# A two-layer encoder on eight cores: x loaded in quarters, the right half of a down product on pairs of halves, the end on two engines

## The diff under test

It has four parts. (1) x is loaded in 256-column quarters instead of 512-column halves, the identity (`first`) is issued behind the first quarter of two row tiles, the first weight tile lands in two halves on two queues and is split in halves; the order of splits and sums of squares in the first projections is moved, tile 4's split comes after the first norm, and the fillers there are 24 and 5 in place of 20. (2) The right half of layer 1's down product (columns 512 to 1023) uses split tiles and split activations (`hid1`, made by ScalarE and VectorE) in three fp32r matmuls; where tiles are split is given by a table, `SPLIT_AT`. (3) The residual rows are added into the two down banks by an identity matmul each (`residual`), in place of VectorE additions behind the product, and the fillers ahead of the last gate transpose are 10 in place of 18. (4) At the end the sums of squares read the banks, and the two halves of the output are scaled on ScalarE and VectorE and stored from two queues.

```diff
--- before.py
+++ after.py
@@ -51,6 +51,8 @@
 CHUNK = 4
 PR_SLOTS = 4
 SPLIT_AHEAD = 7
+SPLIT_AT = {1: (1, 2, 3, 4, 5, 6, 7, 8, 9, 9), 5: (1, 2, 3, 4, 10, 11, 12)}
+SPLIT_AT.update({m: (1, 2, 3, 4, 5, 6, 9, 10, 11, 12) for m in (2, 3, 4)})
 TURN_LATER = 6
 BY_ROWS = ((0, "A", 0), (1, "A", 2), (1, "B1", 1))
 IN_SLOTS, W_SLOTS = 4, 4
@@ -234,7 +236,7 @@
     sums = [[("square", l, "mix", t, c)] for c in range(2) for t in range(NT)]
     first = qkv_items(l, [("A", c) for c in range(3)])
     for k in range(KD):
-        items += turns(l, "mix", k, k + 1) + sums[k]
+        items += turns(l, "mix", k, k + 1) + (sums[k - 1] if k else []) + (sums[k] if k == KD - 1 else [])
         if k:
             items += flat(first[2 * k - 2:2 * k])
     second, third = qkv_items(l, [("B0", c) for c in range(3)]), qkv_items(l, [("B1", c) for c in range(3)])
@@ -372,12 +374,15 @@
             if m < chunks - 1:
                 items += up[:-1] + [("turn", l, "g", m), ("gate", l, m)] + up[-1:] + [("evac", l, m, 1)]
                 items += down[:1] + [("gelu", l, m)] + down[1:3] + [("turn", l, "u", m), ("hid1", l, m)] + down[3:]
+                items += [("hid1_low", l, m)]
             else:
-                items += up[:1] + [("turn", l, "g", m), ("gate", l, m)] + up[1:] + [("evac", l, m, 1), ("gelu", l, m)]
-                items += down[:2] + [("turn", l, "u", m), ("hid1", l, m)] + down[2:]
+                items += up[:1] + [("residual", l, 0), ("residual", l, 1)]
+                items += [("turn", l, "g", m), ("gate", l, m)] + up[1:] + [("evac", l, m, 1), ("gelu", l, m)]
+                items += down[:2] + [("turn", l, "u", m), ("hid1", l, m), ("hid1_low", l, m)] + down[2:]
         else:
             for c in range(2):
-                items += [x for x in down if x[3] == c] + [("add", l, "down", c, OWN), ("square", l, "final", OWN, c)]
+                items += [x for x in down if x[3] == c] + [("square", l, "final", OWN, c)]
+                items += [("gained", l)] if c == 0 else []
     return items + [("rstd", l, "final")]
 
 
@@ -451,7 +456,7 @@
 
     if it[0] == "score":
         return it[2] == "X" or it[3] % 2 == 0
-    return it[0] in ("turn", "values", "value", "pick") or tile_of(it) is not None
+    return it[0] in ("turn", "values", "value", "pick", "residual") or tile_of(it) is not None
 
 
 def sums_of(it):
@@ -491,16 +496,7 @@
 
 def direct(tile):
 
-    return tile[0] == 1 and tile[1] == "w_down"
-
-
-def split_place(tile):
-
-    l, name, k0, nk, (_, c0, c1) = tile
-    u, m = c0 // FF, c0 % FF // (CHUNK * P)
-    q = u * (KD // nk) + k0 // nk
-    late = q >= 6 and m < 5
-    return m, q, q + (4 if late and m > 1 else 1)
+    return tile[0] == 1 and tile[1] == "w_down" and tile[4][1] == 0
 
 
 def split_engines(tile, j):
@@ -516,7 +512,7 @@
 
 NEXT = None
 WARM = {
-    ("turn", 0, "mix", 0): (20, 3), ("turn", 0, "qk", "A", 0, 1): (6, NEXT),
+    ("turn", 0, "mix", 0): (24, 3), ("qkv", 0, "A", 0, 0, 0): (5, 3), ("turn", 0, "qk", "A", 0, 1): (6, NEXT),
     ("turn", 0, "out", 0): (3, NEXT), ("lin", 0, "outa", 0, 0, 0): (3, NEXT), ("turn", 0, "out", 3): (3, NEXT),
     ("lin", 0, "outa", 0, 0, 3): (3, NEXT), ("lin", 0, "cob", 0, 0, 0): (3, NEXT),
     ("turn", 1, "qk", "B0", 1, 1): (3, NEXT), ("qkv", 1, "B1", 1, 0, 1): (9, 3), ("turn", 1, "mem", 0, 0): (6, NEXT),
@@ -524,7 +520,7 @@
     ("turn", 1, "heads", "B1", 0): (5, NEXT), ("turn", 1, "out", 4): (14, NEXT), ("score", 1, "X", 0): (8, NEXT),
     ("value", 1, "X", 2): (4, NEXT), ("lin", 1, "coa", 0, 4, 0): (3, NEXT), ("turn", 1, "ox", 2): (6, NEXT),
     ("lin", 1, "cob", 0, 4, 0): (3, NEXT), ("gu1", 1, 0, 0, 0): (8, 5), ("turn", 1, "g", 0): (4, 0),
-    ("turn", 1, "g", 1): (6, 0), ("turn", 1, "g", 5): (18, 0),
+    ("turn", 1, "g", 1): (6, 0), ("turn", 1, "g", 5): (10, 0),
 }
 
 
@@ -560,10 +556,12 @@
         self.grow_in = next(self.tile_index[tile_of(it)] for it in items if it[:4] == ("qkv", 1, "B0", 2)) + IN_SLOTS
         attended = items[:items.index(("values", 1, "B1", 0))]
         self.grow_w = sum(ends_tile(it) for it in attended) + W_SLOTS
-        chunk_first = {}
-        for i, t in enumerate(self.tiles):
-            if t[:2] == (1, "w_gu"):
-                chunk_first.setdefault(split_place(t)[0], i)
+        chunk_first = {it[2]: self.tile_index[tile_of(it)] for it in items if it[:2] == ("gu1", 1) and it[3:] == (0, 0)}
+        place = {}
+        for m, at in SPLIT_AT.items():
+            own = [i for i in self.split_tiles if chunk_first[m] <= i < chunk_first.get(m + 1, len(self.tiles))]
+            assert len(own) == len(at)
+            place.update({i: chunk_first[m - 1] + n for i, n in zip(own, at)})
 
         after = {}
         for i in self.split_tiles:
@@ -574,12 +572,11 @@
             elif i >= self.grow_w + W_MORE:
 
                 last = max(last, i - SPLIT_AHEAD)
-                if self.tiles[i][:2] == (1, "w_gu") and split_place(self.tiles[i])[0]:
-                    m, _, place = split_place(self.tiles[i])
-                    assert self.before_split(i) <= chunk_first[m - 1] + place
-                    last = chunk_first[m - 1] + place
+                if i in place:
+                    assert self.before_split(i) <= place[i]
+                    last = place[i]
             after.setdefault(last, []).extend(("part", 0, i, s) for s in range(2))
-        self.items = after["start"][:2]
+        self.items = after["start"][:1]
         ended = told = 0
         for it in items:
             if it in WARM:
@@ -587,10 +584,12 @@
             self.items.append(it)
             if it[:3] == ("turn", 0, "mix") and it[3] in (1, 3, 5):
 
-                self.items += after["start"][it[3] + 1:it[3] + 3]
+                self.items += {1: after["start"][1:2], 3: after["start"][2:6], 5: after["start"][6:8]}[it[3]]
+            if it == ("rstd", 0, "mix"):
+                self.items += after[0]
             if told < ended and on_tensor_engine(it):
 
-                self.items += after.get(told, [])
+                self.items += after.get(told, []) if told else []
                 told += 1
             if it == ("values", 1, "B1", 0):
                 self.items += after["attention done"]
@@ -619,7 +618,7 @@
                 self.part_number[it[2:]] = self.total[by]
             self.total[kind] = self.total.get(kind, 0) + 1
             self.number[it] = self.total[kind]
-            if kind in ("raw", "rawq", "split", "pick", "add"):
+            if kind in ("raw", "rawq", "split", "pick", "add") or it[:3] == ("square", 1, "final"):
                 accs += 1
                 self.acc[it] = accs
             if kind == "rstd":
@@ -685,13 +684,14 @@
         PS = ctx.enter_context(nc.psum_tensor("ps", [P, 8, 512], F32))
 
         first_landed, tables_landed, later_landed = sem("first_landed"), sem("tables_landed"), sem("later_landed")
-        x_landed = [[sem(f"x_landed{t}_{c}") for c in range(2)] for t in range(NT)]
+        x_landed = [[sem(f"x_landed{t}_{q}") for q in range(4)] for t in range(NT)]
         masks_landed, gain_landed, out_landed = sem("masks_landed"), sem("gain_landed"), sem("out_landed")
         mem_landed = [sem(f"mem_landed{b}") for b in range(NM)]
         w_landed = [sem(f"w_landed{s}") for s in range(2 * IN_SLOTS)]
         whole_landed = [sem(f"whole_landed{s}") for s in range(WHOLE_SLOTS)]
         w_hi = {e: sem(f"w_hi_by_{e}") for e in ("act", "pool", "dve")}
         w_lo = {e: sem(f"w_lo_by_{e}") for e in ("pool", "dve")}
+        first_tile_landed, first_tile_split = sem("first_tile_landed"), sem("first_tile_split")
         w_freed = sem("w_freed")
         acc_ready, turned, scored = sem("acc_ready"), sem("turned"), sem("scored")
         heads_out, valued = sem("heads_out"), sem("valued")
@@ -708,7 +708,8 @@
         conv_done, gelu_done, hid_made, hid_hi, hid_lo = (sem("conv_done"), sem("gelu_done"), sem("hid_made"),
                                                           sem("hid_hi"), sem("hid_lo"))
         down_ready, evacuated = sem("down_ready"), sem("evacuated")
-        dve_step, act_step, final_scaled = sem("dve_step"), sem("act_step"), sem("final_scaled")
+        dve_step, act_step, gained = sem("dve_step"), sem("act_step"), sem("gained")
+        final_scaled = [sem(f"final_scaled{c}") for c in range(2)]
 
         HIT, LOT = 0, 1
 
@@ -778,6 +779,10 @@
             return [R[:, at + s * SEQ:at + (s + 1) * SEQ] for s in range(2)]
 
 
+        def hid1(m):
+            at = TILE + m % 2 * 2 * CHUNK * P
+            return [XT[:, at + s * CHUNK * P:at + (s + 1) * CHUNK * P] for s in range(2)]
+
         gate_rows = [AO[:, b * SEQ:(b + 1) * SEQ] for b in range(2)]
         gate = [AO[:, (2 + b) * SEQ:(3 + b) * SEQ] for b in range(2)]
         gelu = [AO[:, (4 + b) * SEQ:(5 + b) * SEQ] for b in range(2)]
@@ -833,6 +838,22 @@
         def make_part(eng, i, s):
 
             src, (hi, lo) = landed_tile(i)[0], split_tile(i)
+            if i == 0:
+
```

(116 more changed lines are left out.)

## What the kernel has to compute

```python
def conv_ffn(h, w_gu, conv_w, conv_b, w_down):
    g, u = jnp.split(h @ w_gu, 2, axis=-1)            # 1024 -> 2 x 2816
    gp = jnp.pad(g, ((0, 0), (1, 1), (0, 0)))
    gc = gp[:, :-2] * conv_w[0] + gp[:, 1:-1] * conv_w[1] + gp[:, 2:] * conv_w[2] + conv_b
    a = jax.nn.gelu(gc, approximate=False) * u
    return a @ w_down                                  # 2816 -> 1024

def trunk(x, mem, ...):                                # fp32, x is (1, 512 or 256, 1024)
    for l in range(2):
        x = x + token_mixer(rms_norm(x, g_mix[l]), w_in[l], ...)
        x = x + cross_attention(rms_norm(x, g_cross[l]), mem, ...)
        x = x + conv_ffn(rms_norm(x, g_ffn[l]), w_gu[l], conv_w[l], conv_b[l], w_down[l])
    return rms_norm(x, g_final)
```

## Where the time went without the edit

| what | us |
|---|---|
| median of 3 runs | 1074.46 (1073.69 to 1075.07) |
| the profiled execution, its time | 1074.02 |
| its span, slowest core | 1071.9 |
| spans of the 8 cores | 1068.6 to 1071.9 |
| PE busy | 1023.1 (95%) |
| DVE busy | 607.3 (57%) |
| ACT busy | 476.1 (44%) |
| POOL busy | 325.1 (30%) |
| addition into the residual rows on DVE, 128x512, mean of 40 | 0.689 |

### Profiler output for the unedited kernel

One profiled execution on the slowest core, in us unless ns is written; L12 is line 12 of the kernel. 1 busy time (PEld: TensorE's weight loads), 2 busy tenths in 40 slices (PEclk: granted clock), 3 DMA queues, 4 the chain that ended last, 5 costly groups with the idle time before them and its releaser, 6 DMA issues. The chain is left out here.

```text
span 1071.9 us, 16237 instructions; the slowest of 8 cores (1068.6 to 1071.9 us)
## 1 busy us (share of the span) xinstructions
PE 1023.1 (95%) x5996; PEld 869.0 (81%) x5996; DVE 607.3 (57%) x1178; ACT 476.1 (44%) x909; POOL 325.1 (30%) x170
## 2 busy tenths in 40 slices
PE   7999999998999999999999999999999988999997
PEld 7898999777888788888888888888888778877764
DVE  4447656575545668563156631642573667868662
ACT  4256756556365353322122321223454755655531
POOL 0533222112453134444445344444216103000000
PEclk9999999999999999999999999999999999999999
DMA  7421121211432122232232233232355115769971
GB/s 232 140 79 40 41 60 41 79 40 40 118 100 84 55 77 94 86 102 97 96 98 99 99 98 98 89 108 86 113 186 167 40 40 177 236 179 286 327 265 62
DMA packets 33915, 122.09 MB, mean 114 GB/s; under 512 B 3760, under 2 KB 3888, under 8 KB 33712
## 3 DMA queue, kind: packets, MB, share of 16 engines
q1 hardware_dynamic: 31968, 114.83, 34.1%
q10 hardware_dynamic: 1872, 6.24, 2.0%
HBM read 120.53 MB, written 0.52 MB: 113 GB/s over the span
## 5 line engine op out<-in xcount | busy, mean ns | idle before, releaser
L845 POOL TENSOR_TENSOR w_lo<-w_landed_tile,w_hi 128x1024 fp32r<-128x1024 f32 x113 | 273.6, 2423 | 450.8 <-ACT w_hi L848 424.0
L1099 PE MATMUL ps<-w_hi,x_turned 128*128 128x256 f32 (+1 forms) x1152 | 262.9, 312 | 8.9 <-DVE x_turned L1703 6.0
L1099 PE MATMUL ps<-x_turned,w_hi 128*128 128x512 f32 (+1 forms) x784 | 240.6, 388 | 0.3 <-DVE x_turned L1703 0.3
L848 ACT CAST w_hi<-w_landed_tile 128x1024 fp32r<-128x1024 f32 x132 | 138.4, 1050 | 185.2 <-PE ps L1099 181.0
L1099 PEld LDWEIGHTS ps<-w_hi,x_turned 128*128 128x128 f32 x1152 | 193.4, 193 | 19.2 <-issue 11.5
L1099 PE MATMUL ps<-w_lo,x_turned 128*128 128x256 f32 (+1 forms) x576 | 174.9, 304 | 0.0
L1099 PEld LDWEIGHTS ps<-x_turned,w_hi 128*128 128x128 f32 x784 | 145.6, 188 | 30.1 <-DVE x_turned L1703 0.7
L1099 PE MATMUL ps<-w_hi,regions 128*128 128x512 f32 (+1 forms) x532 | 159.6, 378 | 1.0 <-DVE regions L1703 0.7
L1099 PE MATMUL ps<-x_turned,w_lo 128*128 128x512 f32 (+1 forms) x392 | 151.8, 387 | 0.0
L1099 PEld LDWEIGHTS ps<-w_lo,x_turned 128*128 128x128 f32 x576 | 111.5, 194 | 3.0 <-issue 0.2
L1099 PEld LDWEIGHTS ps<-w_hi,regions 128*128 128x128 f32 x532 | 97.9, 188 | 19.4 <-ACT regions L848 0.9
(11 more groups left out here) (167 smaller groups left out, 1395.2 us busy)
## 6 DMA issues: line engine op xcount, KB each, us to landing
w_landed_tile<-weights_dram SPq DMA_DIRECT2D x154, 512.0 KB, 3.5
x_residual<-weights_dram SPq DMA_DIRECT2D x40, 512.0 KB, 5.9
scratch<-weights_dram SPq DMA_DIRECT2D x8, 512.0 KB, 8.2
probs<-weights_dram SPq DMA_DIRECT2D x6, 512.0 KB, 8.0
masks_conv_pick<-weights_dram SPq DMA_DIRECT2D x4, 512.0 KB, 6.0
attention_out<-weights_dram SPq DMA_DIRECT2D x4, 512.0 KB, 9.1
masks_conv_pick<-later_dram ACTq DMA_DIRECT2D x1, 1560.0 KB, 9.8
x_residual<-x_in_dram ACTq DMA_DIRECT2D x4, 256.0 KB, 8.9
```

Of the source, the lines that this page charges most:

```text
L845: ins = eng.tensor_tensor(lo, src, hi.bitcast(F32), ALU.subtract)
L848: ins = eng.copy(hi, src) if plan.engines[i][0] == "act" else eng.tensor_copy(hi, src)
L1099: ins = pe.matmul(dst, lhsT, rhs, start=start, stop=stop, skip_group_check=True)
```

## A guess before measuring

TensorE, busy 95% of the span, was taken as the bound. Start 5 us, down product 4.0 us, residuals against fillers (+1.7, -1.9 us) and end 1.4 us summed to 10.5 us; less 1.5 us for waits: 1065.4 us, range 1061.0 to 1072.0.

## Timing with the edit

About level: a run takes 0.38% more time than it did.

The changed kernel takes 1079.11 us (median of 5 runs, four of them within 1077.8 to 1079.9 us; before 1075.07 us over the same comparison). The ratio is 1.0038, 95% interval 1.0023 to 1.0053: 0.4% slower. Forecast were 1065.4 us.

A forecast was written before the change was run, and what follows sets the result against it.

The forecast's parts named there:

- The start: Start of the kernel: x turned earlier, no idle time before the first projections, GpSimd's subtraction moved away; together about 5 us less.
- the cost of the splits: Layer 1's down product: 11 more tiles at 1.2 us on VectorE, busy 17.4 of 20 us; 1.5 us taken off for waits.
- The gain of the pairs: Right half of layer 1's down product: a block takes 0.68 us instead of 0.86 us, 4.0 us less over 22 blocks.
- an earlier turning: Start: TensorE begins to turn x about 1.5 us earlier than at 11.11 us, where it had waited for the identity.
- idle time ahead of the first projection: Start: TensorE's idle time before the first projections goes, with filler matmuls around the turning; 1 to 1.5 us less.
- moving GpSimd's subtraction out of VectorE's way: Start, at 29.7 us: TensorE's 2.3 us idle behind a VectorE subtraction of 3.3 us shrinks; some 2 us returned.
- The end: End of the kernel: VectorE's last addition (0.69 us) leaves the chain, one of two scalings goes to ScalarE; 1.4 us less.
- The residual products and the shorter filler run: Layer 1's down product: two residual products add 1.7 us, 16 fewer of 36 filler instructions take away 1.9 us.
- The rival of the prediction: Layer 1's chunks: TensorE waits for VectorE's extra 3 us in five chunks, 15 us more, about 1079 us; slower at 0.06.

## Review

### Why the prediction was wrong

**The main cause.** The kernel became 0.4% slower (ratio 1.0038, 1.0023 to 1.0053), and by far the largest part is that the stretch of layer 1's feed-forward part from the first gate transpose to the last transposes of u became 3.8 us longer (96.7 against 92.9 us, median of 8 cores), where the feed-forward part was forecast about 4 us shorter. The start added 2.3 us, what comes behind the stretch gave back 1.8 us. With the right half of the down product alone put back to whole fp32 matmuls, that stretch took 92.8 us.

What made it longer is the order of work on ScalarE. Each chunk goes round a loop: TensorE transposes the gate sums, VectorE convolves them, ScalarE applies gelu, then casts weight tiles, and then evacuates the next chunk's gate sums, that is, copies them out of PSUM, so that TensorE can transpose them. The change put the cast of the activations' high half into ScalarE's queue ahead of casts and evacuation. ScalarE stops about 2 us in front of it in each of five chunks until VectorE has multiplied gelu by u (10.4 us in all), and one or two casts of down tiles come on top. Ahead of the second chunk's gate, gelu to evacuation took 8.8 us in place of 4.3 us, and the second chunk's gate transposes came 17.1 us behind the first ones in place of 14.2 us: 2.9 of the 3.8 us. TensorE waited 5.0 us in all for evacuations, where the median core had not waited before. With only the new cast moved to GpSimd, which idles there, the stretch took 93.7 us: 3.0 of the 3.8 us were gone. On core 2 the sum closes: 6.9 us of new waits, 2.5 us less to do for TensorE, and a stretch 4.3 us longer.

**The step that failed: the cost of the splits.** The prediction took off 1.5 us for waits and looked for them on VectorE, by its busy share of 17.4 of 20 us. VectorE did stay below full (17.2 of 20 us) and TensorE waited for none of its low halves there. The largest price was on ScalarE, busy only 8 to 15 of 20 us before, whose work was not looked at: the diff puts a wait for VectorE into its queue. A busy share says nothing of that; the loop of gate transposes, convolution, gelu, casts and evacuation does.

**What holds the loop once the stop is gone.** Medians of the cores that kept their clock, in us; the last two columns are for the second chunk, up to the evacuation of the third.

| kernel | from one chunk's gate transposes to the next one's, chunks 1 to 5 | gate transposes to gelu | gelu to evacuation |
|---|---|---|---|
| before | 14.2, 18.7, 18.8, 18.7 | 8.7 | 8.0 |
| changed | 17.1, 19.3, 19.2, 19.1 | 9.5 | 9.0 |
| the activations' cast on GpSimd | 14.5, 19.3, 19.0, 18.9 | 11.8 | 6.6 |
| the right down tiles' casts on GpSimd | 15.2, 20.2, 19.8, 19.7 | 11.4 | 8.0 |

The move of the activations' cast gained 2.6 us by the second chunk and only some 0.4 us behind it. There the casts end sooner, so that more of VectorE's subtractions stand ahead of the next convolution, and gelu comes later by nearly as much as the stop had cost. One core of that run shows it alone: no cast waited for a landing between gelu and evacuation, and still each of its three later gates came 0.6 us late for TensorE, 18.8 us behind the one before. VectorE is not full (17.5 of 20 us); what counts is what stands ahead of the convolution in its queue. This is read from the traces; no run moved the convolution ahead of the subtractions.

**The clock behind the first wait cost nothing in this stretch.** On five of eight cores of the changed kernel the 2.7 us wait was followed by 3.4 us at a granted clock of 0.5, that is 1.2 GHz; on the kernel before no core had such a stretch there. Core 1 of the changed kernel (columns: stretch, PE, PEld, DVE, ACT, POOL busy, granted clock, DMA share, GB/s):

```profile
982.00:985.40 3.40, 2.73 (x9) 2.38 (x10) 3.40 (x4) 3.40 (x5) 0.00 (x0) 0.50 0.89 252
```

On these five cores u's transposes of that chunk came 25.0 to 25.1 us behind the first gate transpose, on the other three 23.8 us. But the third chunk's gate transposes came at 36.4 us on all eight, since they wait for the evacuation anyway: the five had no wait there, the three one of 1.1 to 1.2 us.

**The gain of the pairs was sized right, and could not be had.** The forecast was 0.86 us less 0.68 us, 0.18 us a block. From a gate's transposes to u's transposes, where one tile of two blocks lies and nothing waits, core 2 went from 6.98 us (996.40 to 1003.38) to 6.67 us (1000.91 to 1007.58): 0.16 us a block. Over the eight right tiles in the stretch that is 2.5 us that TensorE really has less to do. With the stop gone the stretch was nevertheless 93.7 us, 0.8 us above before, and with one cast less between gelu and evacuation as well it was 93.9 us. Beside VectorE's queue the landings have a part: ScalarE's waits for them were 0.9 us in the changed kernel, 5.2 us with the one move and 10.9 us with one cast less as well. In the first 20 us of the stretch the DMA engines were busy for 0.96 of the time before, for 0.95 with the product put back, and for 0.74 to 0.78 in every version with the pairs, and three tiles fewer had landed by then; from 20 to 60 us it was 0.94 to 1.01 in all of them. A split tile lands in one of eight slots, which a split has to free, while whole tiles have six of their own (`WHOLE_SLOTS`), and the pairs leave fewer tiles to these six. That this is the reason, and how much of the 0.8 us it costs, is argued; no run changed the slots.

**The start: the first gain came in part, the last was undone by the same edit.** Forecast were 5 us: 1.5 us by an earlier turning, 1 to 1.5 us of idle time ahead of the first projection, and 2 us from moving GpSimd's subtraction out of VectorE's way. The turning and the first projection both came 1.8 us earlier (projection at 11.3 against 13.1 us): from the one to the other it is 2.4 us as before (2.5 us), so the idle time was filled by the new filler matmuls and gave nothing. GpSimd's subtraction, moved behind the norm, hit the scaling of the rope tables, which took 2.94 us in place of 0.69 us and which the rope products and the first transposes of layer 0 hang on; and two weight tiles in a row on VectorE made TensorE wait 2.7 to 4.3 us at 22 us (the prediction had named that one, without a price). By the first gate transpose of layer 1 the kernel was 2.3 us behind, a miss of 7 us. With the one subtraction put back ahead of the norm the same point was reached at 961.0 us, 4.3 us earlier than in the changed kernel and 2.0 us earlier than before, a part of it by the clock (cores with the same clock at the start differ by 1.5 to 1.9 us): this move is the main cost at the start. The step that failed: the collision was counted as removed and not followed to its new place.

That a VectorE instruction with two SBUF operands and a GpSimd subtraction don't share but block each other is read from these rows: VectorE's 1.23 us became 3.3 us before, its 0.69 us became 2.94 us after, each time beside a GpSimd instruction of 2.4 to 2.5 us. The Trainium skill, page "SBUF — State Buffer", section "SBUF: two separate sides", says that the pair of ports the two have in common is an exclusive lock for the whole instruction, which takes in a VectorE instruction with two SBUF inputs against a GpSimd one that reads SBUF; the trace agrees (2.94 us is 0.69 us and nearly the whole of GpSimd's 2.40 us).

**The end: half right.** Forecast were 1.4 us: 0.7 us by the addition that leaves the chain and 0.7 us by scaling on two engines. Measured 0.8 us (with the down product put back, 14.1 us against 14.9 us from the last transposes of u). The addition is gone from the chain. The second scaling gave next to nothing: from the last rstd instruction to the end of the span are 4.26 us before and 4.18 us after (medians of 8 cores). On core 2 the scalings end 0.7 us sooner, but the two stores, 0.08 us apart on two queues in place of one behind the other, end 3.2 us after the last is issued in place of about 2.5 us. Why they take longer is not tested. The residual products and the shorter filler run came out nearly as forecast: together they left the stretch as it was (92.8 against 92.9 us with the product put back; 0.2 us less forecast), and the fillers took 2.39 us for 20 instructions in place of 4.18 us for 36.

**The rival of the prediction.** Its way to the slower side, VectorE holding TensorE for 3 us a chunk and 1079 us, met the time by chance. TensorE did not wait for all of VectorE's new work (new waits of 5 us in place of 15 us), and its 1079 us takes off the whole 10.5 us of gains, the product's included, of which only the smaller part came. VectorE's queue does hold the loop in the later chunks, but by what stands ahead of the convolution, and for some tenths of a us a chunk.

### What to carry to other kernels

Price a new instruction on a side engine by what it waits for and by what stands behind it in that engine's queue, not by its own length: here 0.62 us of cast brought about 2 us of stop in each chunk, in front of the one result that TensorE needed next. Follow the whole loop from one result of TensorE to the next one that it needs: when one stop in it goes, the next queue takes over, here VectorE's, and the gain ends there. When a collision of VectorE and GpSimd is moved, look up which VectorE instruction it lands on. Where a loop over other engines and the landings take as long as TensorE's own work, a product made cheaper on TensorE gives nothing.

### What the runs showed that was not expected

- A wait of TensorE can be followed by a lower clock, and not on each core. In the middle of the feed-forward part it cost nothing, as the next gate had to be waited for anyway (36.4 us on all eight cores). At the start it did cost: core 7 of the changed kernel ran two stretches of 6.8 us at 0.5 (from 22.4 and 39.4 us), reached the first gate transpose at 968.4 us against a median of 965.3 us, and ended as the slowest, 1078.1 against a median of 1075.3 us.

- GpSimd casts 128x1024 at about 2.0 us each (3.94 us for two), where ScalarE takes 1.05 us; but a cast of 128x512 took it 0.62 us while VectorE waited for the result, the same as on ScalarE.
